# Second expert weight filled through a queue of its own, issued by GpSimd

**Profile.** One profiled execution on the slowest core, in us unless ns is written; L12 is line 12 of the kernel. 1 busy time (PEld: TensorE's weight loads), 2 busy tenths in 40 slices (PEclk: granted clock), 3 DMA queues, 4 the chain that ended last, 5 costly groups with the idle time before them and its releaser, 6 DMA issues.

```text
span 1261.4 us, 14407 instructions
## 1 busy us (share of the span) xinstructions
PE 1163.7 (92%) x5540; PEld 572.1 (45%) x5540; DVE 338.5 (27%) x820; ACT 182.1 (14%) x354; POOL 27.8 (2%) x54
## 2 busy tenths in 40 slices
PE   8999999698899999999998998989998989898996
PEld 6887888387333433434333333334333323232332
DVE  3795424515112121220212121212112021212123
ACT  3114213103010101011110101011110101010102
POOL 4000001100000000000000000000000000000000
PEclk9999999798889999999999999999999999999999
DMA  9398433993689999999999999999999999999993
GB/s 304 91 291 275 137 102 134 357 410 122 241 351 418 428 428 428 427 429 428 426 430 426 429 428 428 428 427 429 427 430 426 429 428 428 427 430 426 430 427 143
DMA packets 65381, 457.38 MB, mean 363 GB/s; under 512 B 4788, under 2 KB 33676, under 8 KB 41030
## 3 DMA queue, kind: packets, MB, share of 16 engines
q1 hardware_dynamic: 63408, 452.26, 87.5%
q10 hardware_dynamic: 1117, 3.04, 0.6%
q0 software_dynamic: 832, 1.76, 0.5%
HBM read 453.71 MB, written 3.81 MB: 363 GB/s over the span
## 4 chain that ended last, share of the span: by engine, by line
PE 56%; DMA 37%; DVE 4%; ACT 2%; issue 1%; ACTq 0%; POOL 0%; SPq 0%; DVEq 0%
DMA ring<-in_w_e 36%; PE ps L1539 21%; PE ps L1250 11%; PE ps L1558 8%; PE ps L1269 3%; PE ps L1501 3%; DVE ring L955 2%; PE ps L1510 2%; PE ps L1453 1%; PE ps L1412 1%; PE ps L1548 1%; PE ps L1499 1%; PE ps L1197 1%; PE ps L1186 1%; PE ps L1444 1%
## 5 line engine op out<-in xcount | busy, mean ns | idle before, releaser
L1539 PE MATMUL ps<-ring,mix 128*64 128x512 f32 x2016 | 452.2, 597 | 27.1 <-DMA ring<-in_w_e 25.0
L1539 PEld LDWEIGHTS ps<-ring,mix 128*64 128x64 f32 x2016 | 137.1, 137 | 326.6 <-issue 257.1
L1558 PE MATMUL ps<-ring,mix 128*64 128x512 f32 x1024 | 232.7, 607 | 22.0 <-issue 11.0
L1103 DVE TENSOR_SCALAR mix<-ps 128x512 f32<-128x512 f32 x32 | 22.1, 692 | 601.4 <-PE ps L1539 601.4
L1558 PEld LDWEIGHTS ps<-ring,mix 128*64 128x64 f32 x1024 | 78.7, 139 | 155.4 <-issue 141.2
L686 ACT ACTIVATE mix<-mix 128x512 f32<-128x512 f32 x32 | 20.2, 630 | 415.8 <-DVE mix L1103 415.8
L1510 PEld LDWEIGHTS ps<-mix 128*128 128x128 f32 x544 | 68.0, 200 | 14.4 <-issue 13.0
L1510 PE MATMUL ps<-mix 128*128 128x128 f32 x544 | 72.6, 288 | 1.3 <-ACT rstd L668 1.3
L696 ACT ACTIVATE mix<-ps 64x512 f32<-64x512 f32 x64 | 37.9, 592 | 226.5 <-PE ps L1558 226.1
L1090 DVE SCALAR_TENSOR_TENSOR mix<-mix,gates 128x1024 f32<-128x1024 f32 x16 | 20.5, 1284 | 151.5 <-ACT mix L696 151.5
L1501 PE MATMUL ps<-mix 128*128 128x512 f32 x128 | 59.2, 605 | 1.3 <-ACT mix L696 1.3
(11 more groups left out here) (294 smaller groups left out, 657.7 us busy)
## 6 DMA issues: line engine op xcount, KB each, us to landing
ring<-in_w_e SPq DMA_DIRECT2D x190, 2048.0 KB, 23.7
ring<-in_w_in SPq DMA_DIRECT2D x8, 1024.0 KB, 15.2
ring<-in_cache_mem_k SPq DMA_DIRECT2D x8, 1024.0 KB, 4.9
ring<-in_cache_mem_v SPq DMA_DIRECT2D x8, 1024.0 KB, 8.4
ring<-in_w_k SPq DMA_DIRECT2D x4, 1024.0 KB, 8.9
ring<-in_w_v SPq DMA_DIRECT2D x4, 1024.0 KB, 12.5
ring<-in_w_out SPq DMA_DIRECT2D x4, 1024.0 KB, 12.4
ring<-in_w_q SPq DMA_DIRECT2D x4, 1024.0 KB, 12.0
```

The lines of the kernel that those rows point to most:

```text
L1103: dve.tensor_scalar(g1, ps[0][:, :], LIMIT, None, ALU.min).then_inc(S["g_clamped"], 1)
L1539: m = pe.matmul(ps[gu][CAP * i:CAP * i + CAP, :], xeT[:, k, CAP * e2:CAP * e2 + CAP], g_u[gu][:, 512 * i:512 * i + 512], start=False, stop ...
L1558: m = pe.matmul(ps[3][CAP * i:CAP * i + CAP, :], hTv[:, k % 4, CAP * (k // 4):CAP * (k // 4) + CAP], ring[:, s, D * (k % 2) + 512 * i:D * ...
```

**Old kernel.**

- time, median of three runs: 1260.92 us
- the profiled execution: its time, its span: 1263.79 us, 1261.4 us
- TensorE (PE) busy: 1163.7 us, 92% of the span
- VectorE, ScalarE, GpSimd busy: 338.5, 182.1, 27.8 us
- bytes moved, mean rate: 457.38 MB, 363 GB/s
- shares of the chain that ended last: PE 56%, DMA 37%, DVE 4%

**Computes.**

```python
def run_block(args):
    e, idx = args
    xb = x_pad[idx]
    gu = xb @ w_e1[e] + b_e1[e]          # w_e1[e]: 1024 x 2048
    g, u = gu[:, :D_EXPERT], gu[:, D_EXPERT:]
    g = jnp.minimum(g, SWIGLU_LIMIT)
    u = jnp.clip(u, -SWIGLU_LIMIT, SWIGLU_LIMIT)
    h = (u + 1.0) * (g * jax.nn.sigmoid(SWIGLU_ALPHA * g))
    return h @ w_e2[e] + b_e2[e]         # w_e2[e]: 1024 x 1024
```

**Modification.** The second weight of each expert is issued by GpSimd into its own queue, with the same waits on `freed`; the sync engine keeps the first weight and the bias rows. Landings of the second weight are counted on two semaphores of their own, on which `down` waits. The sizes, slots and sources of the transfers are the same.

```diff
         names = """...
-        head_filled consts zeroed ident_ready pick_ready freed kc_freed
+        head_filled second0_filled second1_filled consts zeroed ident_ready pick_ready freed kc_freed
...
             def fill(e, s, free):
 
                 sp.wait_ge(S["freed"], free)
-                if s < W_SLOTS:
-                    src = a["w_e1"][0][bass.ds(e, 1), s * P:(s + 2) * P, :].rearrange("o (p t) c -> p (o t c)", t=2)
-                else:
-                    j = s - W_SLOTS
-                    src = a["w_e2"][0][bass.ds(e, 1), j * 2 * P:(j + 2) * 2 * P, :].rearrange(
-                        "o (p t) c -> p (o t c)", t=4)
+                src = a["w_e1"][0][bass.ds(e, 1), s * P:(s + 2) * P, :].rearrange("o (p t) c -> p (o t c)", t=2)
                 dst = ring[:, s:s + 2, :].rearrange("p s c -> p (s c)")
                 sp.dma_start(dst, src).then_inc(filled[s], 16)
 
             def expert(e, b, first=0):
 
-                for s in range(first, RING, 2):
+                for s in range(first, W_SLOTS, 2):
                     fill(e, s, RING * b + freed_after(MOE0 + s + 1 - RING))
...
             for s in range(0, HEAD_SLOTS, 2):
                 fill(1, s, freed_after(MOE0 + s + 1 - RING))
-            for s in range(W_SLOTS, RING, 2):
-                fill(0, s, freed_after(MOE0 + s + 1 - RING))
             sp.wait_ge(S["tm_turned"], 6)
             fill_head(3)
...
             for s in range(HEAD_SLOTS, W_SLOTS, 2):
                 fill(1, s, freed_after(MOE0 + 2 * (s + 1 - HEAD_SLOTS)))
-            expert(1, 1, W_SLOTS)
             with sp.Fori(2, NE) as e:
...
+            def second_weight(e, b):
+
+                for s in range(W_SLOTS, RING, 2):
+                    j = s - W_SLOTS
+                    pool.wait_ge(S["freed"], RING * b + freed_after(MOE0 + s + 1 - RING))
+                    src = a["w_e2"][0][bass.ds(e, 1), j * 2 * P:(j + 2) * 2 * P, :].rearrange(
+                        "o (p t) c -> p (o t c)", t=4)
+                    pool.dma_start(ring[:, s:s + 2, :].rearrange("p s c -> p (s c)"), src).then_inc(S[("second0_filled", "second1_filled")[j // 2]], 16)
+
+            second_weight(0, 0)
             pool.wait_ge(S["xnt_kept"], 6)
             pool.memset(acc, 0.0).then_inc(S["acc_zeroed"], 1)
-
+            with pool.Fori(1, NE) as e:
+                second_weight(e, e)
...
                     if k % 4 == 0:
-                        pe.wait_ge(filled[s], 16 * b + 16 * fills_before(MOE0 + s))
+                        pe.wait_ge(S[("second0_filled", "second1_filled")[k // 4]], 16 * b + 16)
```

More of the change, by code:

```diff
@@ L474, in _ @@
             pool.memset(lg, 0.0).then_inc(S["lg_zeroed"], 1)
+            def second_weight(e, b):
[6 more added lines that the diff above has]
+            second_weight(0, 0)
             pool.wait_ge(S["xnt_kept"], 6)
             pool.memset(acc, 0.0).then_inc(S["acc_zeroed"], 1)
+            with pool.Fori(1, NE) as e:
+                second_weight(e, e)
+            pool.wait_ge(S["nblk_ready"], 1)
+            n = pool.value_load(nblk[0:1, 0:1], min_val=0, max_val=P)
+            with pool.If(n > 0):
+                pool.wait_ge(S["table_ready"], 1)
+                with pool.Fori(0, n) as j:
+                    e = pool.value_load(tabi[0:1, 0, bass.ds(j, 1)], min_val=0, max_val=NE - 1)
+                    second_weight(e, j + NE)
         @block.scalar
```

**Outcome.** The edit cost 0.65% of the run time.

The changed kernel takes 1270.08 us (median of four runs, 1269.21 to 1270.6) against 1260.93 us for the kernel before on the same chip. The ratio is 1.0065, with a 95% interval of 1.0049 to 1.0081: slower by about two thirds of a per cent. The profiled execution took 1270.07 us, with a span of 1268.5 us, 7.1 us more than the span before. The execution of the kernel before that was profiled is its slowest, 1263.79 us, 2.9 us above the median; so the two traces can show about 7 of the 9 us that lie between the medians.

A forecast was written before the change was run, and what follows sets the result against it. The prediction took transfers to set the pace through the expert stage, TensorE close behind. From 1260.9 us it added 9 for late last-expert pieces and took off 2 at the start: about 1268 us, between 1259 and 1274 us.

The forecast's parts named there:

- The transfers keep their rate and their end: Expert stage: transfers stay at 428 GB/s, and the last byte lands where it does now, near 1241 us.
- The engines serve the two queues by turns: DMA engines, both queues full: the last expert's second weight takes half the rate from its first weight's last pieces.
- The pieces of the last expert land late and move the end: End of the stage: the last expert's last first-weight pieces land up to 9.4 us later, near 1241 us, delaying everything behind.
- The middle of the stage keeps its pace: Middle of the expert stage: pace unchanged, with one expert's 12 pieces of 1 MB taking about 29.4 us.
- GpSimd's issue costs nothing on the path: End of the stage: issuing the second weight from GpSimd adds no time on the path of the late pieces.
- One or two microseconds back at the start: Start of the stage: first expert's pieces no longer queue behind its second weight, which may give back 1 or 2 us.
- The sum: Whole kernel: 1260.9 + 9 - 2, about 1268 us, with 0.67 for slower by over 0.2%.
- The strongest way to the other side: The sync engine's queue keeps its lead, so the end stays and only the start's gain is left: 1258.5 us.

**Why the prediction was right, and where its mechanism was off.**

The main cause of the 9 us is the order of landing. With one queue, the first weight of an expert (for the matmuls called `up`) always landed ahead of its second (for `down`). With two, the engines serve both queues by turns, so second-weight pieces, which are needed later, take transfer time from first-weight pieces that TensorE is about to need. TensorE therefore runs some 7 us later against transfers that end when they always did. With the second weight of expert 30 alone moved to GpSimd's queue, the kernel took 1272.52 us (ratio to the kernel before 1.0084); with the last eight put back into the sync engine's queue and 24 left in GpSimd's it took 1261.14 us (ratio 1.0004).

**The transfers keep their rate and their end: right.** The forecast was that neither changes. Both kernels move 428 GB/s between 500 and 700 us, and the last piece lands at 1241.5 us before and 1240.3 us after.

**The engines serve the two queues by turns: right.** The last two first-weight pieces of expert 30 landed 4.9 us apart before and 9.8 us apart after, while that expert's second weight was landing. The Trainium skill, "DMA: Bandwidth & Descriptors", section "Queues, rings and completion order", says that each engine goes round among the queues it has work for, packet by packet. The trace agrees as to the shares: at twice the distance, the first weight has half of the rate. In what portions the engines change over, no run shows.

**The pieces of the last expert land late and move the end: wrong in the place.** The prediction let the last first-weight piece of expert 31, the last one, land up to 9.4 us later, near 1241 us, and all behind it follow. It landed at 1234.9 us, 3.2 us later, and before TensorE came to it at about 1238.9 us: TensorE does not wait for expert 31 at all, and with expert 31's second weight alone put back into the sync engine's queue the kernel still took 1269.08 us. The last wait is for expert 30, whose last first-weight piece lands at 1207.88 us instead of 1202.21 us. The 7.01 us by which the last `down` starts later add up from rows: 5.67 us for that landing, 1.70 us because the 16 matmuls behind it took 5.35 instead of 3.65 us, less 0.36 us that the kernel before lost in expert 31, where its matmuls from 1228.00 us on were spread over 7.45 instead of 7.09 us.

**The middle of the stage keeps its pace: right, but it carries the loss.** The prediction placed the whole loss at the end of the stage. The timelines of TensorE place it near the start. TensorE needs 55.56 us for a pair of experts where it waits for no transfer, the transfers about 58.8 us (25.2 MB at 428 GB/s), so it eats up a reserve of landed pieces and then goes at the transfers' pace. The reserve lasted until 607 us before and until 528 us after, and by 600 us TensorE was 7.2 us behind. The other traces agree: with two queues from the start of the stage the first such wait begins between 497 and 529 us, and where expert 30 alone was moved, so that one queue served until then, it begins at 664 us. Nothing gives the lead back as long as the order stays shared. Once the order is put back, TensorE can regain 58.8 - 55.56 us a pair, 1.6 us an expert. With four experts put back the trace shows just that, 3.3 us a pair: TensorE is 7.57 us behind at expert 27's `down`, 4.28 us at expert 29's and 1.03 us at expert 31's. So an early loss alone does not count; what counts is that the order stays shared up to the last experts. The times fit within their spread: going by the ratios, two experts put back (1266.25 us) recovered 4.4 us, four (1264.08 us) 5.7 us, and eight (1261.14 us) 7.7 of 8.2 us, where 1.6 us an expert makes 3.2 us, 6.5 us and the whole.

**GpSimd's issue costs nothing on the path: right.** With the second weights on ScalarE's hardware queue in its place the kernel took 1270.29 us, the same. What counts is that there are two queues, not who issues or which kind of queue it is. The Trainium skill, same page, section "Issuing engines are not separate DMA queues", says that transfers issued from several engines run on the same 16 DMA engines and interleave; the unchanged 428 GB/s agrees.

**One or two microseconds back at the start: not shown.** The prediction took off 2 us because the first expert's pieces no longer queue behind its second weight. An early `down`, that of expert 3, starts at 424.93 us instead of 425.89 us, 0.96 us earlier. But a kernel whose start of the stage was as before had it at 425.07 us, and others with two queues from the start had it from 423.23 to 426.35 us, so that much lies between executions, and this term of the sum stands unproved.

**The sum: right in size, by terms of which only the sharing stands.** The prediction had 9 us for a late last expert less 2 us at the start, 1268 us in all, with a range to 1274 us; measured were 1270.08 us, and 7.01 us at the last `down` of the profiled execution. That the size came out is in part luck: the piece that was to be up to 9.4 us late was 3.2 us late and held up nothing, and the loss came from pieces of earlier experts. The strongest way to the other side, that the sync engine's queue keeps its lead, did not occur, as the pieces 9.8 us apart show.

Three things are left open. Runs of one kernel with two queues differ by up to 5.9 us (1265.79 to 1271.69 us with expert 31 put back). The traces show single groups of 16 matmuls at 5.35 instead of 3.65 us in some of them, which may be part of it; no run isolates this. Two of the 9 us between the medians are not in the two traces, whose spans differ by 7.1 us. And a kernel that keeps two queues but holds each second weight until its first weight has landed was not tried.

**What to carry to other kernels.**

Where transfers set the pace, as here, a second queue added no rate (428 GB/s with one and with two); it took away the order. One queue filled in the order of use is a schedule, and splitting it handed half of the rate to whatever was in the other queue, needed or not: two pieces landed 9.8 us apart instead of 4.9 us. Where an engine lives on a reserve and is only a few per cent faster than the transfers (55.56 against 58.8 us here), a lead once lost is regained at that small difference, so a disturbance in one late expert cost as much as one in all of them (1272.52 against 1270.08 us).

**What the runs showed of the hardware.**

After the wait of 3.27 us for the last first-weight piece of expert 30, in the changed kernel, TensorE's granted clock fell. These are two stretches of that trace, on either side of the start of those 16 matmuls (the last three columns are granted clock, DMA share and GB/s):

```profile
1200.00:1207.80 7.80, 4.66 (x22) 1.29 (x18) 0.00 (x0) 0.00 (x0) 0.00 (x0) 1.00 1.00 425
1207.80:1213.30 5.50, 5.38 (x17) 1.55 (x17) 0.00 (x0) 0.00 (x0) 0.00 (x0) 0.69 1.01 429
```

A mean of 0.69 is part of the stretch at 1.2 and part at 2.4 GHz, and it cost 1.70 us: these 16 matmuls took 5.35 us, against 3.65 us at full clock. The length of the wait alone did not decide it: with the second weights in ScalarE's queue the matmuls after a wait of 2.26 us at the same place took 3.65 us, and in the changed kernel those after 2.93 us at 1148.87 us also took 3.65 us (granted clock 1.00 from 1148.8 to 1152.5 us), while those after 1.97 us at 1060.94 us took 5.35 us (0.68 from 1060.9 to 1066.2 us). The waits of 1.2 us in the kernel before were each followed by 3.65 us from 1010 us on. Sharing also gathers short waits into fewer long ones. These are TensorE's waits for pieces of the first weight in the two kernels (total us, number, longest), before and after:

```profile
PE ps L1539 <- DMA ring<-in_w_e: 25.0, 21, 1.3
```

```profile
PE ps L1549 <- DMA ring<-in_w_e: 29.7, 14, 3.3
```
